# Merge-gate projections of a backbone block moved from the merge loop into the RWKV and third stages, through memory

## The diff under test

Gate tiles are made by `project` like all others, their sigmoids are written to one of two staging buffers and sent by ACT to a new memory array `gate_tiles` (256 KB a tile). Where they are made: in each half of stage 2, six between the preparation's units and after them, four during the inversion; in stage 3, eight after the `lg` tiles and four after the tail. `FILL` = 5 is the number of 1 MB groups (two tiles each) per half. Of the eight `ada` steps of each half, the last five are moved from between the units to after the score products; PE then waits for all of them before it goes on. The unit loop now waits at q = 1 for all three copies of v and for the bonus copy. The merge loop loses its gate matmuls, its sigmoids on ACT and its gate weights (four transfers of 512 KB a block); SP loads the four gate tiles of a block in one 1 MB transfer instead, after the block's last DVE step two blocks earlier. Seven unused constant tables (896 columns of 128 rows) go.

```
+FILL = 5
 def weight_groups():
...
-        g += ada[NADA * (h + 1):NADA * (h + 2)]
+        own = ada[NADA * (h + 1):NADA * (h + 2)]
+        late = merge[FILL * h:FILL * (h + 1)]
+        g += own[0:3] + late[0:3]
+        for n in range(3, NADA):
+            g.append(own[n])
+            g += late[n:n + 1]
...
+        if name == "lg":
+            g += merge[2 * FILL:2 * FILL + 4]
+    g += merge[2 * FILL + 4:]
...
+def gate_out(k, act, name, j):
+    n = int(name[5:])
+    m, b = n // 2, 2 * (n % 2) + j
+    q = 2 * n + j
+    T, lat, _ = tile_banks(k, name, j)
+    act.wait_ge(k.sem("tile_done"), T + 1)
+    if q >= 2:
+        act.wait_ge(k.sem("gates_out%d" % (q % 2)), 16 * (q // 2))
+    act.activation(k.stage[:, q % 2, :], lat, ACT.Sigmoid, bias=k.col("b_merge", b * KT + m)).then_inc(k.sem("tile_free"), 1)
+    act.wait_ge(k.sem("tile_free"), T + 1)
+    act.dma_start(k.gates_dram[m, b], k.stage[:, q % 2, :]).then_inc(k.sem("gates_out%d" % (q % 2)), 16)
...
@@ Stage2.tensor, unit q (half g) @@
-                if 1 <= q < NADA - 2:
-                    if q == 1:
-                        pe.wait_ge(k.sem("v_copied"), 3 * g + 1)
-                    self.ada(pe, g, q + 2, 0)
-            pe.wait_ge(k.sem("v_copied"), 3 * (g + 1))
-            pe.wait_ge(k.sem("tile_free"), TILE0["ada%d" % (NADA * (g + 1))] + NADA)
-            pe.wait_ge(k.sem("bonus_copied"), g + 1)
+                if q == 1:
+                    pe.wait_ge(k.sem("v_copied"), 3 * (g + 1))
+                    pe.wait_ge(k.sem("bonus_copied"), g + 1)
+                if q % 2:
+                    project(k, pe, *self.fill(g, q // 2), False)
+            for n in range(4, 6):
+                project(k, pe, *self.fill(g, n), False)
             pe.wait_ge(k.sem("unit_half"), 8 * (g + 1))
+            pe.wait_ge(k.sem("tile_free"), self.fill_tile(g, 5) + 1)
...
                 self.turn(pe, d, first)
+            pe.wait_ge(k.sem("blocks_kept"), 4 * (g + 1))
+            for m in range(3, NADA):
+                self.ada(pe, g, m, 4)
+                if m < FILL:
+                    for j in range(2):
+                        project(k, pe, *self.fill(g, 2 * m + j), False)
+            pe.wait_ge(k.sem("tile_free"), TILE0["ada%d" % (NADA * (g + 2) - 1)] + 1)
             pe.wait_ge(k.sem("inverted"), g + 1)
...
@@ Stage2.scalar, unit q, exponentials u @@
-                if 1 <= q < NADA - 2:
-                    self.ada_out(act, g, q + 2, 0)
+                if q % 2:
+                    gate_out(k, act, *self.fill(g, q // 2))
...
+                if u in (1, 3):
+                    gate_out(k, act, *self.fill(g, 4 + u // 2))
...
+            for m in range(3, NADA):
+                self.ada_out(act, g, m, 4)
+                if m < FILL:
+                    for j in range(2):
+                        gate_out(k, act, *self.fill(g, 2 * m + j))
             act.wait_ge(k.sem("inverted"), g + 1)
...
@@ Stage3.tensor (scalar alike, with gate_out), after lg, and after TAIL @@
+        for n in range(4 * FILL, 4 * FILL + 8):
+            project(k, pe, "merge%d" % (n // 2), n % 2, False)
...
+        for n in range(4 * FILL + 8, 4 * KT):
+            project(k, pe, "merge%d" % (n // 2), n % 2, False)
...
@@ Stage4.sync @@
+        sp.wait_ge(k.sem("tile_done"), T_OUT)
+        for n in range(2):
+            sp.wait_ge(k.sem("gates_out%d" % n), 16 * 2 * KT)
         for m in range(2):
-            self.load_gates(sp, m, 0)
+            self.load_gates(sp, m, m)
...
                 sp.wait_ge(k.sem("proj_done"), i * 8 + (4 * u + 4))
-                self.load_merge(sp, m, u)
+                self.load_proj(sp, m, u)
+                sp.wait_ge(k.sem("mix_step"), i * 8 + (4 * u + 8))
+                self.load_gates(sp, m, u)
...
     def load_gates(self, sp, m, par):
+        src = k.gates_dram[span(m, 1)].rearrange("a b p n -> p (a b) n")
+        sp.dma_start(self.gates[par], src).then_inc(k.sem("gates_in%d" % par), 16)
...
@@ Stage4.tensor, inside u, b @@
-                    pe.wait_ge(k.sem("tile_free"), i * 8 + (T_MERGE + q - 3))
-                    for kt in range(KT):
-                        ins = pe.matmul(k.bank[q % 4], w[:, kt, (b % 2) * P:(b % 2 + 1) * P], k.hT[:, kt, CTX:TOK],
-                                        start=(kt == 0), stop=(kt == KT - 1))
-                    ins.then_inc(k.sem("tile_done"), 1)
...
@@ Stage4.vector @@
-                    dve.wait_ge(k.sem("tile_free"), i * 8 + (T_MERGE + q + 1))
+                    if b == 0:
+                        dve.wait_ge(k.sem("gates_in%d" % u), i * 16 + 16)
```

More of the change, by code:

```diff
@@ L167, in weight_groups @@
     ada = [("ada%d" % n, [("w_ada", n * GW, GW, 0)], 1) for n in range(6 * D // GW)]
+    merge = [("merge%d" % (2 * m + h), [("w_in", C_MERGE + (2 * h + b) * D + m * P, P, b * P) for b in range(2)], 2)
+             for m in range(KT) for h in range(2)]
     g = ada[0:NADA]
@@ L224, in __init__ @@
         self.small = a.take(256)
+        self.stage = a.take(2, LAT)
         self.ring_at = a.at
@@ L459, in mix_count @@
 def mix_count(name, j):
-    return TILE0[name] + j - TILE0["lora0"] - (NADA if name[-1] == "1" and name[0] in "rkv" else 0)
+    return TILE0[name] + j - TILE0["lora0"] - (NADA + 2 * FILL if name[-1] == "1" and name[0] in "rkv" else 0)
 RAWW = 1 + CTX + 1 + LAT + 1
@@ L699, in tensor, with fill, fill_tile @@
             ins.then_inc(k.sem("turned"), 1)
+    def fill(self, g, n):
+        return "merge%d" % (FILL * g + n // 2), n % 2
+    def fill_tile(self, g, n):
+        name, j = self.fill(g, n)
+        return TILE0[name] + j
     def ada(self, pe, g, m, bank):
@@ L1496, in scalar @@
             act.activation(k.Al[:, n, :], lat, ACT.Gelu_apprx_tanh).then_inc(k.sem("tile_free"), 1)
+        for n in range(4 * FILL, 4 * FILL + 8):
+            gate_out(k, act, "merge%d" % (n // 2), n % 2)
         for n, (name, j) in enumerate(self.TAIL):
@@ L1751, in __init__ @@
         self.PRflat = b.take(2 * 4 * BT * P)
+        gate_slot = lambda n: k.ring[:, (GIDX["out0"] + 2 + n) % RSLOT, :].rearrange("p (b n) -> p b n", b=4)
+        self.gates = [gate_slot(0), gate_slot(1)]
         self.gs = b.take(4, LAT)
@@ L1783, in sync @@
         k = self.k
+        sp.wait_ge(k.sem("tile_done"), T_OUT)
+        for n in range(2):
+            sp.wait_ge(k.sem("gates_out%d" % n), 16 * 2 * KT)
         for m in range(2):
-            old = GROUPS[GIDX["merge%d" % (2 * m + 1)] - RSLOT]
-            sp.wait_ge(k.sem("tile_done"), TILE0[old[0]] + old[2])
-            self.load_gates(sp, m, 0)
+            self.load_gates(sp, m, m)
         sp.wait_ge(k.sem("ret_out"), 4)
@@ L1892, in tensor @@
                 for b in range(4):
-                    g = g0 + 2 * u + b // 2
-                    if b % 2 == 0:
-                        before = sum(16 * len(GROUPS[x][1]) for x in range(g % RSLOT, g + 1, RSLOT))
-                        pe.wait_ge(k.sem("weights%d" % (g % RSLOT)), i * 32 + before)
                     q = 4 * u + b
-                    pe.wait_ge(k.sem("tile_free"), i * 8 + (T_MERGE + q - 3))
-                    w = k.ring[:, g % RSLOT, :].rearrange("p (k n) -> p k n", k=KT)
-                    for kt in range(KT):
-                        ins = pe.matmul(k.bank[q % 4], w[:, kt, (b % 2) * P:(b % 2 + 1) * P], k.hT[:, kt, CTX:TOK],
-                                        start=(kt == 0), stop=(kt == KT - 1))
-                    ins.then_inc(k.sem("tile_done"), 1)
                     if b == 0:
@@ L1970, in scalar @@
         act.wait_ge(k.sem("ret_out"), 4)
-        with act.Fori(0, 4) as i:
-            for u in range(2):
-                for b in range(4):
-                    q = 4 * u + b
-                    act.wait_ge(k.sem("tile_done"), i * 8 + (T_MERGE + q + 1))
-                    act.wait_ge(k.sem("mix_step"), i * 8 + (q + 1))
-                    act.activation(self.gs[:, q % 4, :], k.bank[q % 4], ACT.Sigmoid,
-                                   bias=self.bmerge(i, u, b)).then_inc(k.sem("tile_free"), 1)
         act.wait_ge(k.sem("proj_done"), 32)
@@ L2456 @@
     "y_done1",
+    "gates_out0",
+    "gates_out1",
+    "gates_in0",
+    "gates_in1",
 ]
```

36 lines of the change are left out of this document (7 added, 29 removed).

## What the kernel has to compute

```
p = h @ w_in                                   # merge: the last 4 * 1024 columns
gates = sigmoid(p.merge + b_merge)             # 4 branches x 1024 channels
mixed = sum(gates[:, :, i] * br_i for i in 0..3)   # br_i = mixer_i @ proj_i, each 512 -> 1024
out = mixed @ w_out
```

## Baseline

| | us |
|---|---|
| median of 3 executions (2213.16 to 2219.24) | 2213.64 |
| the profiled execution | 2218.62 |
| its span | 2216.5 |
| PE busy | 1666.6 |
| DVE busy | 798.3 |
| ACT busy | 375.6 |
| POOL busy | 223.2 |

### Its profile

One profiled execution on the slowest core, in us unless ns is written; L12 is line 12 of the kernel. 1 busy time (PEld: TensorE's weight loads), 2 busy tenths in 40 slices (PEclk: granted clock), 3 DMA queues, 4 the chain that ended last, 5 costly groups with the idle time before them and its releaser, 6 DMA issues.

```text
span 2216.5 us, 21518 instructions
## 1 busy us (share of the span) xinstructions
PE 1666.6 (75%) x8643; PEld 892.5 (40%) x8643; DVE 798.3 (36%) x1252; ACT 375.6 (17%) x701; POOL 223.2 (10%) x354
## 2 busy tenths in 40 slices
PE   6985168984178799196778999999838877787782
PEld 2542157642077545055333444446722222222220
DVE  1439733248723539856353111112521101110114
ACT  2024023123022201155311000000100000000001
POOL 0000011100011129700000100000020000000001
PEclk9997567997558899598988999999859999998996
DMA  9225400023000021010403342242419999999994
GB/s 302 67 95 179 145 1 2 25 95 96 1 1 1 30 67 57 19 38 0 143 0 121 109 109 61 57 132 85 169 48 427 429 429 428 429 428 428 429 427 179
DMA packets 140356, 348.56 MB, mean 157 GB/s; under 512 B 5291, under 2 KB 118301, under 8 KB 126717
## 3 DMA queue, kind: packets, MB, share of 16 engines
q1 hardware_dynamic: 131600, 312.35, 37.4%
q0 software_dynamic: 5904, 26.19, 3.1%
q10 hardware_dynamic: 2782, 9.04, 1.0%
HBM read 321.83 MB, written 25.72 MB: 157 GB/s over the span
## 4 chain that ended last, share of the span: by engine, by line
PE 57%; DVE 20%; DMA 12%; issue 6%; ACT 4%; SPq 1%; POOL 0%; POOLq 0%; DVEq 0%; ACTq 0%
DMA arena<-in_e_w 10%; PE bank L1902 10%; PE bank L444 9%; PE bank L2220 8%; PE bank L1909 5%; DVE arena L1661 5%; PE bank L1922 3%; PE bank L741 2%; PE bank L2234 2%; PE bank L443 2%; DVE arena L1200 2%; DVE arena L1199 2%; PE bank L878 1%; PE bank L868 1%; DMA arena<-in_w_ada 1%
## 5 line engine op out<-in xcount | busy, mean ns | idle before, releaser
L2220 PE MATMUL bank<-arena 128*64 128x512 f32 x1088 | 264.4, 645 | 68.0 <-DMA arena<-in_e_w 49.0
L444 PE MATMUL bank<-arena 128*128 128x512 f32 x624 | 294.4, 601 | 5.5 <-ACT arena L1483 2.9
L1902 PE MATMUL bank<-arena 128*128 128x512 f32 x512 | 227.6, 598 | 1.2 <-issue 1.2
L2220 PEld LDWEIGHTS bank<-arena 128*64 128x64 f32 x1088 | 82.4, 148 | 239.3 <-issue 177.5
L444 PEld LDWEIGHTS bank<-arena 128*128 128x128 f32 x624 | 120.2, 193 | 102.7 <-issue 96.1
L1902 PEld LDWEIGHTS bank<-arena 128*128 128x128 f32 x512 | 98.3, 192 | 126.3 <-issue 126.3
L2234 PE MATMUL bank<-arena 128*64 128x512 f32 x544 | 130.5, 635 | 18.5 <-DVE arena L2280 10.3
L2277 DVE TENSOR_TENSOR arena<-arena,bank 128x512 f32<-128x512 f32 x17 | 17.4, 1026 | 311.9 <-PE bank L2220 311.9
L1909 PE MATMUL bank<-arena 128*128 128x512 f32 x256 | 116.8, 599 | 2.5 <-DMA arena<-in_ret_proj 2.5
L1661 DVE SCALAR_TENSOR_TENSOR arena<-arena 128x512 f32<-128x512 f32 x90 | 102.7, 1141 | 3.2
L1183 DVE TENSOR_TENSOR arena<-bank,arena 128x256 f32<-128x256 f32 (+1 forms) x128 | 54.0, 484 | 137.9 <-PE bank L741 137.4
(11 more groups left out here) (408 smaller groups left out, 2243.0 us busy)
## 6 DMA issues: line engine op xcount, KB each, us to landing
arena<-in_e_w SPq DMA_DIRECT2D x102, 2048.0 KB, 19.6
arena<-in_w_ada SPq DMA_DIRECT2D x24, 1024.0 KB, 6.5
arena<-in_w_in SPq DMA_DIRECT2D x21, 1024.0 KB, 5.2
arena<-in_w_in SPq DMA_DIRECT2D x33, 512.0 KB, 6.2
expert_rows<-arena SPq DMA_DIRECT2D x1, 12288.0 KB, 38.5
expert_rows<-arena ACTq DMA_DIRECT2D x17, 512.0 KB, 11.1
arena<-in_w_out SPq DMA_DIRECT2D x4, 1024.0 KB, 6.3
arena<-in_ret_tables POOLq DMA_DIRECT2D x1, 3648.0 KB, 11.6
```

The costliest lines, as they stand in the source:

```text
L444: last = pe.matmul(lat[:, 0:LAT], lhs, k.hT[:, kt, CTX:TOK], start=(kt == 0), stop=(kt == KT - 1))
L1902: ins = pe.matmul(k.bank[q % 4], w[:, kt, (b % 2) * P:(b % 2 + 1) * P], k.hT[:, kt, CTX:TOK], start=(kt == 0), stop=(kt == KT - 1))
L2220: ins = pe.matmul(bank[2 + w][half(u), :], self.xT[:, kt, half(u)], k.we[name][u][:, kt, :], start=(kt == 0), stop=(kt == KT - 1))
```

## A guess before measuring

PE was taken as the main bound (57% of the span), with the merge loop 324.6 us of PE alone. Terms summed to -138.8 us: 2079.8 from the profiled execution, 2075 from the median, range 2044 to 2108.

## Measured

Run time went down by 6.1%.

| kernel | median us | runs |
|---|---|---|
| before, same set | 2216.44 | 2213.16 to 2220.36 |
| changed | 2080.68 | 2079.12 to 2086.86 |

The ratio is 0.9387 (95% interval 0.9372 to 0.9401): 6.1% faster. The profiled execution of the changed kernel took 2079.12 us, its span 2077.3.

A forecast was written before the change was run, and what follows sets the result against it.

The forecast's parts named there:

- merge loop with its stall: Merge loop: 111.8 us instead of 324.6, -212.8, plus 1 for block 2's reload meeting GpSimd's 7 MB (ends 0 and 8).
- preparations: Stage 2, both halves: six gate tiles each delay VectorE's operands by +17.7 and +18.7, together +36.4 us.
- inversions: Stage 2: gate tiles and ada steps slightly outgrow the 46.5 us cover, +3 a half, +2 for zeroing: +8.
- block scores and scores ahead of them: Half 0 of stage 2: zeroing moves away from the block scores, ending stalls read as late instructions, -5.1 us.
- stage 3 to the conv mean: Eight tiles on the convolution taps' cover, +7.5 us; four uncovered tiles after the tail, +27.5.
- start, to the first bonus copy: Loading-bound start: 459 kB fewer constants, -1.3 us.
- the two scans: Stage 2: the moved zeroing runs under the scan, possibly starving it; taken as 0, bound 5 us.
- my last step: End of the sum: the profiled execution stood 5.0 us above the median, so 2079.8 became 2075 from median 2213.6.
- The 2 us for the zeroing: Half 0's inversion: its last ada rows meet the zeroing of expert rows, +2 us.
- Cover better: Rival, 8%: ACT and DVE take the tiles without delay, no +36 and no +8: 2031 us.
- Reloads late: Rival, 9%: merge-loop block reloads take 22 us instead of 10 throughout, +25: 2100 us.
- the low clock: Rival, 3%: stage 2's gate tiles run at clock 0.5 throughout, +129: 2204 us.

The follow-up runs named there:

- changed_again: The changed kernel run once more with no edit: 2078.81 us, ratio 0.9353 to the kernel before.
- the late burst: Changed kernel with GpSimd's seven router-stage loads (7 MB) started after twelve projection tiles instead of one: 2091.76 us, ratio 0.9422 to before.
- the paced run: Changed kernel with GpSimd's seven loads issued in four parts, after 2, 6, 10 and 14 projection tiles: 2071.19 us, ratio 0.9329 to before.
- short_prep_tiles: Changed kernel with each half's six preparation gate tiles making one of eight contraction steps, ScalarE's work kept: 2046.86 us, ratio 0.9227 to before.
- rows_in_turn: Changed kernel with each inversion's last two ada steps using the gate buffer's halves for their row, not awaiting the previous row: 2071.07 us, ratio 0.9344.
- zero_beside_blocks: Changed kernel with the 12 MB zeroing of expert rows issued earlier on SP's queue, beside half 0's block scores again: 2089.70 us, ratio 0.9423.
- units_ahead: Changed kernel without the bonus-copy wait, half units one pair ahead of gate tiles, exponentials 0 and 1 before the third tile's sigmoid: 2054.26 us, ratio 0.9254.
- all_four: Changed kernel without bonus-copy wait, units one pair ahead, last ada rows in gate buffer, last four tiles in tail gaps, paced loads: 2019.75 us, ratio 0.9112.
- five_and_five: As all_four, but the sixth preparation tile of each half made after the block scores: 2027.01 us, ratio 0.9128 to before.

## Afterwards

### Why the prediction was right, and where its terms were off

| term | predicted | measured |
|---|---|---|
| merge loop with its stall | -211.8 | -209.8 |
| preparations | +36.4 | +35.5 (17.6 and 17.9) |
| inversions | +8.0 | +8.5 (6.1 and 2.4) |
| block scores and scores ahead of them | -5.1 | -8.6 (-6.8 and -1.8) |
| stage 3 to the conv mean | +35.0 | +34.3 |
| start, to the first bonus copy | -1.3 | +2.3 |
| the two scans | 0 | -3.1 |
| the rest | 0 | +1.7 |
| sum | -138.8 | -139.2 |

Each measured term is a difference between two neighbours in the table of milestones; the block scores run there from last operand to their end, the inversions from there to the first triangle product.

*The total.* Against the profiled executions the sum was off by 0.4 us. That is luck in part: single terms are off by 0.5 to 3.6 us, with both signs. The term for the start cannot be read at all: the first bonus copy came between 178.75 and 181.36 us in the twelve profiles of changed kernels, 178.96 before, and in none of them earlier by the 1.3. The 5.7 us between 2075 and the median of 2080.7 are my last step: I took off the 5.0 us by which the profiled execution of before stood above its median, and that of the changed kernel stood 1.6 below its own. changed_again shows where such a difference can come from: the scans at another clock.

*Loop.* Projections come 3.43 apart, as said. The stall at block 2 was 2.68, sized at 1 between ends of 0 and 8; the late burst and the paced run show that it is the burst's, and the late burst that it can cost 12.2, beyond the upper end. The price depends on how near a reload the burst is issued, which I had not considered.

*Preparation.* Right in size and, in the main, in mechanism: the last operands came 55.5 and 54.8 us behind the bonus copy, forecast 55.5. The gaps between units were one of 6.27 and two of 3.57 us, not 4 to 6 each; a pair of half units took 2.6 us, not 3.0, and the cold tile 9.4, not 8.9. I had put the operands behind ScalarE's sigmoid, table load and exponential as well, and the rows have this piece, 3.3 us behind the fourth tile; the run with short tiles shows that it costs only in line with the tiles. Table loads were 1.28 us here too. The Trainium skill, *ScalarE: Activation LUTs*, section "What ACT_TABLE_LOAD costs", counts 2.66 us per switch, and an estimate by it would have added 5.5 us; the next exponential started 0.01 us behind the load (221.83), and no run showed them. What the forecast took as given, and what cost 20 us in all, was the wait for the bonus copy in front of the first tile: it guards a bank that no gate tile writes. I saw that TensorE "has stopped for 7 us" and priced it, and did not ask what the wait protects.

*Inversion.* 6.1 and 2.4 against 5 and 3. rows_in_turn shows that both are the rows in line. Inside the sum two errors offset each other: no cold tile came (the first two tiles took 14.0 us together, not 15.8), and the last two steps of half 0 took 6.1 and 5.5 us instead of 5.2 each. The 2 us for the zeroing were 1.4 (zero_beside_blocks).

*Block scores.* The store moved as said, and zero_beside_blocks shows that its place is worth 4.6 to 5.7 us in the block scores and 7.7 to 8.9 with what follows them. I had read the gaps as instructions arriving late. The timeline only says "issue", but the profile also has a DMA queue named "instruction", and it supports the reading: in every kernel here, each gap of TensorE inside the block scores ended 2.2 to 3.0 us behind a packet of 16 KB on that queue. Without the store the packet came at the latest 0.3 us after TensorE had stopped, and the gaps were at most 2.6 us. In the longest gaps beside the store it came 3.1 us after the stop (before, gap of 5.42) and 2.5 us after it (zero_beside_blocks, gap of 4.89). The Trainium skill, *Runtime: NRT & Kernel Launch*, section "Instruction fetch mechanics", calls the crossing of an instruction block mostly hidden; in these stretches of short matmuls it was not, with or without the store.

I forecast 8.5 us for both halves and 7.4 and 6.7 came. Without the store beside them the block scores took 6.3 to 7.4 us in every kernel where VectorE's last operand ends at least 44.9 us behind the bonus copy, and 8.5 to 9.5 in those where it is about 37 to 38 us (short_prep_tiles, units_ahead, all_four, five_and_five; half 1 of before 8.5). The same queue shows the difference: in the short ones a packet came 0.3 to 1.1 us ahead of the first block score and one gap of about 2 us was left; in the long ones there are two. Why the first packet is early behind a long preparation is open.

*Stage 3.* +34.3 against 35.0. Both parts were right: counted from the gated output the last LRU product ends at 285.2 us instead of 278.4, 6.8 later for eight tiles (forecast 7.5), and from there to the conv mean it is 27.5 us more for the four tiles with no cover. The place of these four, not their number, was the cost: 23.3 of 27.5 us came back in the gaps.

*Rivals.* "Cover better" is what all_four makes of it, by other orders. "Reloads late" did occur at one block, for 2.68 us. The tiles ran at 7.0 us, not 13.7, so the low clock did not occur.

### What to carry to other kernels

Filler work costs what it delays in the order of the engine that does it, so price it as a line of positions: what is queued behind each piece, and who waits for that. Then ask of every wait in front of the filler which buffer it guards; here one that guarded a bank the filler does not write cost 10 us a half. Large transfers that no one needs soon belong in pieces between the reloads of a loop, away from the count that triggers one, and away from stretches of many short instructions.

### What the hardware showed that I had not expected

- A sum of VectorE with both inputs in SBUF stood for as long as GpSimd's 128x4096 addition ran: 8.23 us (1298.70 to 1306.93) beside 1297.57 to 1306.39, and 9.11 in the paced run, instead of 0.69. In all_four two products with one input in PSUM ran on beside it at 0.69 us, and the one sum, started at 1273.59, stood 3.06 us, until 0.6 us behind the addition's end. It fits the Trainium skill, *SBUF — State Buffer*, section "SBUF: two separate sides", where the port pair that VectorE and GpSimd share is a lock held for a whole instruction. Nothing waited for these sums long enough to show.
- Issues on SP's queue can block: 8.58, 8.45 and 8.18 us for one load each, 12 to 14 us behind GpSimd's 7 MB, and 35.47 us for the small list directly behind the 12 MB store (34.52 in zero_beside_blocks). Most other issues of the loop took 0.4 to 0.6 us, the longest 2.3. With the burst in pieces no issue of the loop took over 1.6 us.
- In stretches of short matmuls TensorE stops for about 2 us at a time, up to 5.4 beside a 12 MB store, and goes on 2.2 to 3.0 us behind a 16 KB packet on the instruction queue.
- The granted clock in one and the same scan was 0.75 to 0.81 from run to run, and the scan 166.7 to 155.2 us long: 11.5 us, more than most single edits of this study.
